# A windowed-attention query tile that reads 384 keys instead of 512

## The chip, the cores and the metric

The kernel runs on the 8 cores of one Trainium2 chip, every core with the same program on its own 256 query rows of the sequence; the cores exchange nothing. The metric is the device time of the slowest core, in microseconds (us). PE is TensorE, DVE is VectorE, ACT is ScalarE, POOL is GpSimd, and SP issues the DMAs.

## The reference

One decoder layer. A normalised input goes through one projection into two mixers, whose outputs are joined, projected and followed by an MLP:

```
hn = rms_norm(h, attn_norm_gain);  qa, ka, va, qb, kb, vb = split(hn @ w_in)
qa, ka, qb, kb = rope(rms_norm(...))             # head width 64, first quarter rotated
oa = banded_attention(qa, ka, va, 127, sinks_a)  # mixer A: 8 query heads, 2 key heads
ob = dilated_attention(qb, kb, vb)               # mixer B: 8 heads, three dilated windows
h = h + concat(oa, ob) @ w_out
h = h + square(relu(rms_norm(h) @ w_up)) @ w_down
```

In mixer A query t sees the keys s with 0 <= t - s <= 127, and a learned sink joins its softmax denominator. Sequence 2048, width 1024, MLP width 4096, all in float32.

## The kernel before

**Which rows a core has.** Two cores share 512 consecutive positions, four *spans* (12 to 15) of 128. A core takes two of the four residues modulo 4 as its query rows, so it has 32 rows of each residue from each span. Its input is 11 tiles of 128 rows (`TILE_SPANS`). Tiles 0 and 1 are its own rows, one residue each, spans 12 to 15 in order. Tile 2 holds span 11, tiles 3 and 4 the other core's residues of spans 12 to 15; tiles 5 to 10 are older rows, for mixer B alone. For mixer A the own rows are cut across: its first query tile (g = 0) is spans 12 and 13 of both residues, the second (g = 1) spans 14 and 15. The keys of mixer A lie transposed in `kT_a`, five tiles wide; its values lie in `v_a`, one 128-row block per tile, blocks 0 and 1 already in mixer A's order.

**Numbers.** Every float32 product of the projections and the MLP is made of three products of rounded halves (`hi*hi + hi*lo + lo*hi`), each a weight load and a matmul.

**Stages.** The projection runs in *chunks*, each one tile by 256 columns in two halves of 12 matmuls into one of two PSUM buffers (`proj_ps`); ACT reads the query or key part out of it (L748), DVE the values (`read_chunk`, L982), and PE may begin chunk c only when chunk c - 2 has been read. Mixer A's keys and values are the first five chunks. Then come four *units* of 13 chunks, each for two heads of mixer B and two of mixer A. Attention of a unit is put between later chunks as *items*: one head and one query tile. Mixer A has 16 items, four in each unit, the two of g = 0 first. A unit's steps are `score` (PE: queries by keys into `s_ps`; DVE adds the mask and takes the row minimum in `least`, L1048), `exp` (ACT, L778), `turn_p` (PE transposes the probabilities block by block, L1102; ACT or DVE copies them to `probsT`) and `values` (PE, L1196; DVE divides into `mix`). Unit 0 does its own mixer A items late in its chunks; units 1 to 3 do the mixer B items of the unit before, then their own mixer A items. The tail does the last mixer B items and the output projection, and a second block of code the MLP.

**Order.** `schedule()` writes one list of steps by hand. Every engine walks it and takes the steps that it has a part in, in order, and holds at a semaphore until its inputs are there. So an instruction that waits holds everything behind it on its engine. POOL does the weight scaling (`weigh`, L818: 128x1024 products, SBUF to SBUF) and the second half of the QK norm; it takes part in few steps and runs ahead of the list.

In an item of g = 0 mixer A reads three key blocks (`KEYS_A`: tiles 0, 2, 3), in one of g = 1 four (0, 1, 3, 4). `score_pieces` gives the runs of columns, in tiles, that make one PSUM bank; each run is two matmuls (two halves of the query). `values` makes one product for each block.

Of the kernel before, what the change touches and what calls it, by code (L numbers as in the profile page):

```python
# [5 lines left out]
P = 128  # L6
# [33 lines left out]
Q_TILES = 2  # L40
TILES = 11
LOCAL_TILES = 5
# [2 lines left out]


TILE_SPANS = (tuple(("first", s) for s in range(12, 16)), tuple(("second", s) for s in range(12, 16)),
              (("other", 11), ("own", 11)), (("other", 13), ("other", 12)), (("other", 14), ("other", 15))) + tuple(
                  tuple((r, s) for s in range(4 * k, 4 * k + 4)) for r in ("first", "second") for k in range(3))
TOK = Q_TILES * P  # L50
HALF = P // 2
# [3 lines left out]
KEYS_B = tuple(tuple(range(5 + 3 * g, 8 + 3 * g)) + (g, 1 - g, 2, 3, 4) for g in range(Q_TILES))  # L55


KEYS_A = tuple(tuple(range(g + 1)) + (2 + g, 3 + g) for g in range(Q_TILES))

UNITS = HEADS_B // 2  # L60
ITEMS = 8
# [66 lines left out]
def score_pieces(gi):  # L128

    _, group, _, g = item(gi)  # L130
    if group == "a":
        return [[(0, g + 1), (2 + g, 2)]]
    return [[(5 + 3 * g, 3), (g, 1)], [(1, 4)] if g == 0 else [(0, 1), (2, 3)]]


# [97 lines left out]
def turn_group(kind, u, t0, b=0):  # L233

    return [("turn_qk", GROUP_AT[kind, u, t0], b)]
# [6 lines left out]
def schedule():  # L242
# [20 lines left out]
    for u in range(UNITS):  # L263
        g = gaps[u]
        norms = {5 if u == 0 else 6: ("q", u, 0), 18 if u == 0 else 13: ("k_b", u, 0), 21 + (u + 1 == UNITS): ("k_b", u, 4)}
        if u == 0:
            for at, j in zip((2, 4, 6, 9, 11, 13), range(TURNED, TILES)):
                g[at].append(("x_split", j))
                g[at + 1].append(("squares", j))
            g[0] += [("piece", 4), ("read", CHUNKS_A - 1), ("norm", 0)]  # L270
            g[1] += [("piece", 5), ("norm_root", 0), ("norm", 1)]
            g[2].insert(0, ("norm_root", 1))
            for at, b in ((8, 4), (16, 5)):
                g[at].append(("x_var", b))
                g[at + 1].append(("x_root", b))
                g[at + 2].append(("x_end", b))
            g[13] += [("weigh", 6), ("weigh", 7)]
            g[9] += turn_group("k_a", 0, 0)
            g[11] += turn_group("k_a", 0, 3)
            g[14].insert(0, *turn_group("q", 0, 0, 1))  # L280
            spread(g, 17, 25, attention_beats(items(0, "a")))
        else:
            before = u - 1
            norms[1] = ("k_b", before, 8)
            g[1] += turn_group("k_b", before, 0)
            g[3] += turn_group("k_b", before, 4)
            g[0] += [("piece", 4 + 4 * u + b) for b in range(2)]
            g[12 + (u + 1 == UNITS)] += turn_group("q", u, 0, 1)
            beats = attention_beats(items(before, "b") + items(u, "a"))
            spread(g, 8, halves - 1, beats)  # L290
            g[8] += turn_group("k_b", before, 8)
        for at, group in norms.items():
            g[at].insert(0 if u or at < 18 else len(g[at]), ("norm", GROUP_AT[group]))
            if u == 0 and at == 5:
                g[6].append(("norm_root", GROUP_AT[group]))
            elif u and at == 6:
                g[8].append(("norm_root", GROUP_AT[group]))
            else:
                g[at + 1].insert(0, ("norm_root", GROUP_AT[group]))
        if u + 1 < UNITS:  # L300
            for k, at in enumerate((18, 19, 20)):
                g[at].append(("weigh", 8 + 4 * u + k))
            gaps[u + 1][4].append(("weigh", 11 + 4 * u))
            g[25] += turn_group("q", u, 0)
            for k in range(2):
                g[((17, 19) if u == 0 else (3, 12))[k]].append(("piece", 6 + 4 * u + k))
        else:
            for m in range(OUT_PIECES):
                g[7 + 2 * m].append(("piece", IN_PIECES + m))
            g[20] += turn_group("q", u, 0)  # L310
            g[22] += turn_group("k_b", u, 0)
            g[24] += [("turn_m", t, 0) for t in range(Q_TILES)]
        for k in range(halves):
            c = CHUNKS_A + CHUNKS_U * u + k // 2
            steps += [("chunk", c, k % 2)] + [("read", c)] * (k % 2 and c >= LATE_READS) + g[k]
# [35 lines left out]
def split_phase(nc, x, x_columns, positions, attn_gain, w_in, w_out, mlp_gain, w_up, w_down, head_consts, own_mask,  # L351
# [12 lines left out]
    with ExitStack() as ctx:  # L364
# [18 lines left out]

        qT = sb("qT", [P, 4, 2, TOK], F32R)
        v_b = sb("v_b", [P, 2, TILES, P])
        v_a = sb("v_a", [P, LOCAL_TILES, P])
        own_rows = sb("own_mask_rows", [P, BANK])
        near = sb("near_mask_rows", [P, NEAR_W], BF16)
        a_rows = sb("a_mask_rows", [P, a_mask.shape[1]], BF16)
# [55 lines left out]
        s_done, s_read = sem("s_done"), sem("s_read")  # L445
        sink_in, exp_done = sem("sink_in"), sem("exp_done")
        pv_done, den_done, o_read = sem("pv_done"), sem("den_done"), sem("o_read")
        out_done, own_landed, h_ready, hg_ready = sem("out_done"), sem("own_landed"), sem("h_ready"), sem("hg_ready")
        block = ctx.enter_context(nc.Block())

# [134 lines left out]
        def pieces_by_run(gi):  # L585

            out = []
            for runs in score_pieces(gi):
                col, bank = 0, []
                for t, n in runs:  # L590
                    bank.append((col, t, n))
                    col += n * P
                out.append((bank, col))
            return out

# [8 lines left out]
        def key_columns(gi, t, n):  # L604

            u, group, e, _ = item(gi)
            if group == "b":
                return kT_b[:, e, t * P:(t + n) * P]
            keys = kT_a[:, u // 2, :]
            if t >= Q_TILES:  # L610
                return keys[:, t * P:(t + n) * P]
            halves = keys[:, 0:TOK].rearrange("p (t h q) -> p h t q", t=Q_TILES, h=2)
            return halves[:, t] if n == 1 else halves

        @block.sync
        def _(sp):
# [264 lines left out]
        def _(dve):  # L881
# [103 lines left out]
            def constants():  # L985
# [6 lines left out]
                nc.vector.tensor_tensor(gains[:, 0:2, ROTATED:], gains[:, 0:2, ROTATED:], gains[:, 2:4, ROTATED:], ALU.mult)  # L992
                nc.vector.tensor_scalar(neg_sink, neg_sink, -1.0, None, ALU.mult).then_inc(consts_ready, 1)

            def norm(n):
                heads = GROUPS[n][3] * (4 if GROUPS[n][0] == "q" else 2)
                ss, var = (t[:, n % NORMS, 0:heads] for t in (g_ss, g_var))
                kind, _, t0, _ = GROUPS[n]
                first = raw_slot(kind, t0)
                qk = raw[:, first:first + heads, :]  # L1000
                dve.wait_ge(raw_out, group_chunk(n) + 1)

                wait(dve, g_link, n)

                wait(dve, qk_ready, n - NORMS + 1)
                if n == 0:

                    dve.wait_ge(rope_done, 1)
                nc.vector.tensor_tensor(sq[:, 0:heads, :], qk, qk, ALU.mult).then_inc(g_sq_done, 1)
                dve.wait_ge(g_sq_done, n + 1)  # L1010
                nc.vector.tensor_reduce(ss, sq[:, 0:heads, :], AX.X, ALU.add).then_inc(g_link, 1)
                dve.wait_ge(g_link, n + 1)
                nc.vector.tensor_scalar(var, ss, 1.0 / HD, EPS, ALU.mult, ALU.add).then_inc(g_var_done, 1)
# [58 lines left out]
            def residual(t):  # L1072

                dve.wait_ge(own_landed, 16 * (Q_TILES + 1))
                for c in range(D // 512):
# [4 lines left out]
                    nc.vector.tensor_tensor(hg[t][:, cols], h[:, t, cols], mlp_gain_row[:, cols], ALU.mult) \  # L1080
                        .then_inc(hg_ready, 1)

            does = {"angles": angles, "scale": scale_begun, "begin": begin_piece, "piece": split_piece, "squares": sum_squares, "x_split": split_x, "x_var": x_variance, "x_end": x_inverse, "read": read_chunk, "constants": constants, "norm": norm,
                    "turn_qk": turn_qk, "score": least, "turn_p": turn_p, "values": values, "h": residual}
            for s in steps:
                if s[0] in does:
# [5 lines left out]
        def _(pe):  # L1092
# [65 lines left out]
            def score(gi, k):  # L1158
# [16 lines left out]
                wait(pe, s_read, sp - 1)  # L1175
                for col, t, n in pieces_by_run(gi)[k][0]:
                    for part in range(2):
                        ins = nc.tensor.matmul(s_ps[:, sp % 2, col:col + n * P], qT[:, head, part, g * P:(g + 1) * P],
                                               key_columns(gi, t, n), start=(part == 0), stop=(part == 1))
                ins.then_inc(s_done, 1)  # L1180

# [4 lines left out]
            def values(gi, k):  # L1186
                u, group, e, g = item(gi)
                groups = in_blocks(keys_of(gi))
                if k == 0:
                    pe.wait_ge(v_out, kv_chunks((last_chunk("kv_b", u) if group == "b" else last_chunk("kv_a", 0)) + 1))  # L1190
                    wait(pe, o_read, gi - 1)
                freed(pe, ("turn_p", gi, k))
                for b, t in enumerate(groups[k]):
                    head = e if group == "b" else u // 2
# [340 lines left out]
def neg_masks(times):  # L1535
# [2 lines left out]
    import numpy as np  # L1538

    tiles_b = np.asarray(times).reshape(TILES, P)  # L1540
    halves = tiles_b[0:Q_TILES].reshape(Q_TILES, 2, HALF)
    tiles_a = np.concatenate([halves.transpose(1, 0, 2).reshape(Q_TILES, P), tiles_b[Q_TILES:LOCAL_TILES]])

    def rows(queries, keys, count):
        dist = queries[:, None] - keys[None]
# [12 lines left out]
    own, near = ([rows(tiles_b[g], tiles_b[list(KEYS_B[g][k:k + BLOCKS])].reshape(-1), count) for g in range(Q_TILES)]  # L1558
                 for k, count in ((0, patterns_b), (BLOCKS, others_b)))
    assert np.array_equal(*own)  # L1560
    a = np.concatenate([rows(tiles_a[g], tiles_a[list(KEYS_A[g])].reshape(-1), window_a) for g in range(Q_TILES)], axis=1)
    return own[0], np.concatenate(near, axis=1), a


# [69 lines left out]
```

## Time and profile before

| | |
|---|---|
| three runs | 502.73 us (median), 501.02, 516.06 |
| the profiled execution | 501.88 us |
| its slowest core, core 0, first to last instruction | 500.1 us |
| the other seven cores | 496.7 to 499.0 us |
| PE matmul | 483.1 us busy, 97% |
| DVE, ACT, POOL | 305.6 us (61%), 241.0 us (48%), 131.0 us (26%) |

A busy share is the share of the span in which the engine ran an instruction; matmuls overlap, so a matmul's own duration (about 280 ns for 256 columns) is not what it adds to the chain. What it adds is the distance to the start of the next one. The 1.8 us between core 0's span and the time of the execution lie outside the instructions.

### The profile page before, as it was taken

What the parts mean: (1) busy time and instruction counts of PE and PEld (TensorE: products, weight loads), DVE (VectorE), ACT (ScalarE), POOL (GpSimd) and SP (SyncE); (2) the same over time, 40 slices, a digit from 0 to 9 for tenths busy, and PEclk for the clock granted to TensorE, in tenths of its full rate; (3) what the DMA queues carried; (4) which work ended last, traced back from release to release, by engine and by line L of the source; (5) the groups of instructions that cost most, each with busy time, mean ns of one, the idle gap of its engine ahead of it and who ended that gap; (6) DMA issues with size and microseconds to landing.
All of it is one profiled execution on the core that took longest, in us unless ns stands there. A gap on an engine that the chain in (4) does not pass through costs nothing. (4 is left out here: it accounts for less than half of the span.)

```text
span 500.1 us, 9246 instructions; the slowest of 8 cores (496.7 to 500.1 us)
## 1 busy us (share of the span) xinstructions
PE 483.1 (97%) x3513; PEld 455.0 (91%) x3513; DVE 305.6 (61%) x590; ACT 241.0 (48%) x457; POOL 131.0 (26%) x280
## 2 busy tenths in 40 slices
PE   6999798999999999999999999999999999999996
PEld 6989798999999999999999898878899988999885
DVE  5587766787348673488767547283555455554554
ACT  3566743645326543446555343273544455444550
POOL 0487947572534542336303200000000000000000
PEclk9899989999999999999999999999999999999999
DMA  6934921211003010023220321284555555456622
GB/s 143 359 116 164 317 92 64 85 43 43 1 2 103 26 43 1 1 85 128 85 85 1 129 84 42 107 258 165 187 169 185 198 190 186 170 189 197 191 97 84
DMA packets 17756, 60.22 MB, mean 120 GB/s; under 512 B 2224, under 2 KB 2480, under 8 KB 17712
## 3 DMA queue, kind: packets, MB, share of 16 engines
q1 hardware_dynamic: 17712, 59.63, 35.6%
q8 instruction: 28, 0.46, 0.4%
q14 instruction: 16, 0.13, 0.1%
HBM read 58.57 MB, written 1.05 MB: 119 GB/s over the span
## 5 line engine op out<-in xcount | busy, mean ns | idle before, releaser
L1143 PE MATMUL proj_ps<-w_hi,xT_hi 128*128 128x256 f32 x456 | 133.8, 294 | 1.9 <-DVE w_lo L924 1.1
L1145 PE MATMUL proj_ps<-w_hi,xT_lo 128*128 128x256 f32 x456 | 129.6, 284 | 0.0
L1144 PE MATMUL proj_ps<-w_lo,xT_hi 128*128 128x256 f32 x456 | 129.5, 284 | 0.0
L1143 PEld LDWEIGHTS proj_ps<-w_hi,xT_hi 128*128 128x128 f32 x456 | 87.7, 192 | 3.0 <-DVE w_lo L924 1.4
L1144 PEld LDWEIGHTS proj_ps<-w_lo,xT_hi 128*128 128x128 f32 x456 | 87.8, 193 | 0.1
L1145 PEld LDWEIGHTS proj_ps<-w_hi,xT_lo 128*128 128x128 f32 x456 | 87.7, 192 | 0.0
L1393 ACT ACTIVATE relu<-up_ps 128x256 f32<-128x256 f32 x28 | 10.8, 386 | 82.2 <-PE up_ps L1271 82.2
L1428 DVE CAST hidden_hi<-hidden 128x256 fp32r<-128x256 f32 x28 | 8.2, 293 | 66.5 <-ACT hidden L1395 66.5
L748 ACT ACTIVATE own_rows<-proj_ps,x_inv 128x128 f32<-128x128 f32 (+1 forms) x57 | 21.7, 381 | 52.8 <-PE proj_ps L1145 49.2
L1408 DVE TENSOR_TENSOR w_lo<-w_stage,w_hi 128x1024 fp32r<-128x1024 f32 x33 | 39.3, 1223 | 3.2 <-ACT w_hi L1374 3.2
L1102 PE MATMUL t_ps<-ident,probs 128*128 128x128 f32 x216 | 33.3, 277 | 4.0 <-DMA probs<-x_in 2.3
L818 POOL TENSOR_TENSOR w_stage<-w_stage,attn_gains 128x1024 f32<-128x1024 f32 (+1 forms) x18 | 33.2, 1861 | 12.2 <-DMA w_stage<-w_in_in 12.2
L847 POOL TENSOR_TENSOR g_tmp<-g_root 128x8 f32<-128x8 f32 (+2 forms) x18 | 4.6, 253 | 113.8 <-ACT g_root L757 113.6
L1271 PE MATMUL up_ps<-xT_hi,w_lo 128*128 128x256 f32 x120 | 33.9, 282 | 0.0
L1270 PE MATMUL up_ps<-xT_lo,w_hi 128*128 128x256 f32 x120 | 33.9, 282 | 0.0
L1269 PE MATMUL up_ps<-xT_hi,w_hi 128*128 128x256 f32 x120 | 33.9, 282 | 0.0
L1374 ACT ACTIVATE w_hi<-w_stage 128x1024 fp32r<-128x1024 f32 x33 | 33.3, 1044 | 0.2 <-DMA w_stage<-w_down_in 0.2
L778 ACT ACTIVATE probs<-probs,neg_max 128x1024 f32<-128x1024 f32 (+2 forms) x32 | 29.0, 905 | 8.5 <-DVE neg_max L1048 8.5
L1196 PEld LDWEIGHTS up_ps<-v_b,probsT 128*128 128x128 f32 x256 | 31.8, 192 | 0.4
L1196 PE MATMUL up_ps<-v_b,probsT 128*128 128x64 f32 x256 | 32.1, 268 | 0.0
L924 DVE TENSOR_TENSOR w_lo<-w_stage,w_hi 128x1024 fp32r<-128x1024 f32 (+1 forms) x22 | 25.9, 1186 | 9.6 <-ACT w_hi L697 9.1
L982 DVE TENSOR_SCALAR v_b<-proj_ps,x_inv 128x128 f32<-128x128 f32 x44 | 15.4, 349 | 25.0 <-ACT own_rows L748 24.5
(222 smaller groups left out, 1151.4 us busy)
## 6 DMA issues: line engine op xcount, KB each, us to landing
w_stage<-w_up_in SPq DMA_DIRECT2D x32, 512.0 KB, 4.3
w_stage<-w_down_in SPq DMA_DIRECT2D x32, 512.0 KB, 3.3
w_stage<-w_in_in SPq DMA_DIRECT2D x16, 512.0 KB, 4.8
w_stage<-w_out_in SPq DMA_DIRECT2D x8, 512.0 KB, 3.3
probs<-x_in SPq DMA_DIRECT2D x6, 512.0 KB, 8.9
mix<-x_in SPq DMA_DIRECT2D x4, 512.0 KB, 10.8
w_stage<-w_in_in SPq DMA_DIRECT2D x4, 256.0 KB, 7.1
v_b<-x_columns_in SPq DMA_DIRECT2D x2, 512.0 KB, 7.1
```

What stands on the lines that cost most here:

```text
L778: nc.scalar.activation(row, row, ACT.Exp, scale=-1.0, bias=neg_max[:, gi % PROBS, last:last + 1], accum_out=den[:, gi % DENS:gi % DENS + 1 ...
L818: nc.gpsimd.tensor_tensor(blocks, blocks, by, ALU.mult).then_inc(w_scaled, 1)
L1102: ins = nc.tensor.transpose(t_ps[:, tu % 2, k, :], rows[:, (first + k) * P:(first + k + 1) * P], ident[:])
L1143: nc.tensor.matmul(out, xT_hi[:, t, k, :], hi[:, :, k, :], start=(k == 0), stop=False)
L1144: nc.tensor.matmul(out, xT_hi[:, t, k, :], lo[:, :, k, :], start=False, stop=False)
L1145: ins = nc.tensor.matmul(out, xT_lo[:, t, k, :], hi[:, :, k, :], start=False, stop=(k == KT - 1))
L1196: ins = nc.tensor.matmul(o_ps[:, gi % 2, 0:HD], pT[:, p_slot[gi, k], b * P:(b + 1) * P], v, start=(k + b == 0), stop=(k == len(groups) - 1 ...
L1269: nc.tensor.matmul(out, w_hi[:, k, :], rows_hi[:, :, k, :], start=(k == 0), stop=False)
L1270: nc.tensor.matmul(out, w_hi[:, k, :], rows_lo[:, :, k, :], start=False, stop=False)
L1271: ins = nc.tensor.matmul(out, w_lo[:, k, :], rows_hi[:, :, k, :], start=False, stop=(k == KT - 1))
L1374: nc.scalar.activation(weights(n)[0], stage[:, k % STAGES_2, :], ACT.Copy).then_inc(w_hi_done, 1)
L1408: nc.vector.tensor_tensor(lo, stage[:, k % STAGES_2, :], hi.bitcast(F32), ALU.subtract).then_inc(w_lo_done, 1)
```

## The change

Items of g = 1 read three blocks, spans 13 to 15 of the own rows and spans 13 to 15 of the others. Tile 3 now holds the others' span 12 before span 13, so that spans 13 to 15 of the others are the 192 columns from the middle of tile 3 to the end of tile 4, and the own 192 keys are columns 32 to 127 of tiles 0 and 1. A 128-key block is now made of pieces of old blocks, so DVE copies values once into two new blocks of `v_a` (5 and 6): four copies of 32 rows and two of 64 rows, by 128 columns. They stand after gap 14 of unit 0 in the list (`regroup`), and PE waits for them ahead of the first values of g = 1. The mask of mixer A becomes 768 columns wide instead of 896.

```
 TILE_SPANS = ...
-              (("other", 11), ("own", 11)), (("other", 13), ("other", 12)), (("other", 14), ("other", 15))) + tuple(
+              (("other", 11), ("own", 11)), (("other", 12), ("other", 13)), (("other", 14), ("other", 15))) + tuple(
...
-KEYS_A = tuple(tuple(range(g + 1)) + (2 + g, 3 + g) for g in range(Q_TILES))
+KEYS_A = ((0, 2, 3), (5, 6, 4))
+BLOCKS_A = 7
+SPAN_KEYS = P // 4
...
-        return [[(0, g + 1), (2 + g, 2)]]
+        return [[(0, 1), (2, 2)] if g == 0 else [(0, 1.5), (3.5, 1.5)]]
...
             g[13] += [("weigh", 6), ("weigh", 7)]
+            g[14].append(("regroup",))
...
-        v_a = sb("v_a", [P, LOCAL_TILES, P])
+        v_a = sb("v_a", [P, BLOCKS_A, P])
...
             if t >= Q_TILES:
-                return keys[:, t * P:(t + n) * P]
-            halves = keys[:, 0:TOK].rearrange("p (t h q) -> p h t q", t=Q_TILES, h=2)
-            return halves[:, t] if n == 1 else halves
+                return keys[:, int(t * P):int((t + n) * P)]
+            own = keys[:, 0:TOK].rearrange("p (t q) -> p t q", t=Q_TILES)
+            return own[:, :, 0:HALF] if n == 1 else own[:, :, SPAN_KEYS:]
...
+            def regroup():
+
+                dve.wait_ge(v_out, LOCAL_TILES)
+                parts = [(5, 0, 0, 1, 1), (5, 1, 1, 0, 1), (5, 2, 1, 1, 1), (5, 3, 0, 3, 1), (6, 0, 1, 2, 2), (6, 2, 3, 2, 2)]
+                for to, at, block, begin, spans in parts:
+                    nc.vector.tensor_copy(v_a[SPAN_KEYS * at:SPAN_KEYS * (at + spans), to, :],
+                                          v_a[SPAN_KEYS * begin:SPAN_KEYS * (begin + spans), block, :]).then_inc(regrouped, 1)
...
                     wait(pe, o_read, gi - 1)
+                    if group == "a" and g == 1:
+                        pe.wait_ge(regrouped, 6)
```

On PE, in unit 1, the end of the mixer B items and the mixer A items, without the projection matmuls between them (left out); `t_ps<-probs` is `turn_p`, `s_ps<-kT_a` a score, `up_ps<-v_b` or `v_a` the values. Before:

```order
L1196 MATMUL up_ps<-v_b,probsT 128x64 x4
L1102 MATMUL t_ps<-ident,probs 128x128 x3
L1178 MATMUL s_ps<-kT_a,qT 128x256 x4
...
L1196 MATMUL up_ps<-v_a,probsT 128x64 x3
L1102 MATMUL t_ps<-ident,probs 128x128 x4
...
L1196 MATMUL up_ps<-v_a,probsT 128x64 x4
```

and now:

```order
L1211 MATMUL up_ps<-v_b,probsT 128x64 x4
L1115 MATMUL t_ps<-ident,probs 128x128 x3
L1191 MATMUL s_ps<-kT_a,qT 128x192 x4
...
L1211 MATMUL up_ps<-v_a,probsT 128x64 x3
L1115 MATMUL t_ps<-ident,probs 128x128 x3
...
L1211 MATMUL up_ps<-v_a,probsT 128x64 x3
```

Each item of g = 1 has one transpose and one value product less, and its four score matmuls are 192 columns wide; nothing changes place.

On DVE, in unit 0, from the queries' last split (`qT`) over the reads of chunks 12 and 13 (`v_b`) to the first item's mask and minimum (the instruction from `s_ps` and `a_mask_rows`). Before:

```order
L1020 TENSOR_TENSOR qT<-t_ps,qT 64x256 x4
L982 TENSOR_SCALAR v_b<-proj_ps,x_inv 128x128
L940 TENSOR_SCALAR x_var<-x_ss 128x3
L982 TENSOR_SCALAR v_b<-proj_ps,x_inv 128x128
L1038 COPY probs<-head_rows 128x1
L1048 ISA probs,neg_max<-s_ps,a_mask_rows,head_rows 128x384
```

and now:

```order
L1033 TENSOR_TENSOR qT<-t_ps,qT 64x256 x4
L1005 COPY v_a<-v_a 32x128 x4
L1005 COPY v_a<-v_a 64x128 x2
L987 TENSOR_SCALAR v_b<-proj_ps,x_inv 128x128
L945 TENSOR_SCALAR x_var<-x_ss 128x3
L987 TENSOR_SCALAR v_b<-proj_ps,x_inv 128x128
L1051 COPY probs<-head_rows 128x1
L1061 ISA probs,neg_max<-s_ps,a_mask_rows,head_rows 128x384
```

The six copies stand ahead of the read of chunk 12.

## Rows read from the trace of the kernel before

**Rows 1.** The page: busy time of the engines.
```profile
PE 483.1 (97%) x3513; PEld 455.0 (91%) x3513; DVE 305.6 (61%) x590; ACT 241.0 (48%) x457; POOL 131.0 (26%) x280
```

**Rows 2.** Timeline of PE, unit 1: start, length (us), instruction.
```profile
126.70 0.70 PE L1178 MATMUL s_ps<-kT_a,qT 128*128 128x128 f32 x4
127.24 0.28 PE L1143 MATMUL proj_ps<-w_hi,xT_hi 128*128 128x256 f32 x1
...
133.67 0.50 PE L1102 MATMUL t_ps<-ident,probs 128*128 128x128 f32 x3
133.93 0.72 PE L1178 MATMUL s_ps<-kT_a,qT 128*128 128x256 f32 x4
134.49 0.28 PE L1143 MATMUL proj_ps<-w_hi,xT_hi 128*128 128x256 f32 x1
...
139.02 0.78 PE L1196 MATMUL up_ps<-v_a,probsT 128*128 128x64 f32 x6
139.63 0.61 PE L1102 MATMUL t_ps<-ident,probs 128*128 128x128 f32 x4
140.00 0.36 PE L1143 MATMUL proj_ps<-w_hi,xT_hi 128*128 128x256 f32 x1
...
144.00 1.00 PE L1196 MATMUL up_ps<-v_a,probsT 128*128 128x64 f32 x8
144.81 0.36 PE L1143 MATMUL proj_ps<-w_hi,xT_hi 128*128 128x256 f32 x1
```

**Rows 3.** Timeline of PE, unit 0: chunk 14 begins; a wait.
```profile
69.54 0.28 PE L1143 MATMUL proj_ps<-w_hi,xT_hi 128*128 128x256 f32 x1
...
77.92 0.66 PE L1102 MATMUL t_ps<-ident,probs 128*128 128x128 f32 x4 [1.65 <-ACT probs L778]
```

**Rows 4.** Timeline of DVE, unit 0; in brackets idle time and what ended it.
```profile
64.60 1.73 DVE L1020 TENSOR_TENSOR qT<-t_ps,qT 64x256 fp32r<-64x256 f32 x4 [3.24 <-ACT qT L765]
66.37 0.35 DVE L982 TENSOR_SCALAR v_b<-proj_ps,x_inv 128x128 f32<-128x128 f32 x1
66.63 0.98 DVE L940 TENSOR_SCALAR x_var<-x_ss 128x3 f32<-128x3 f32 x1
69.21 0.35 DVE L982 TENSOR_SCALAR v_b<-proj_ps,x_inv 128x128 f32<-128x128 f32 x1 [1.60 <-ACT own_rows L748]
69.48 0.14 DVE L1038 COPY probs<-head_rows 128x1 f32<-128x1 f32 x1
69.54 0.61 DVE L1048 CUSTOM_DVE_ANT_0 probs<-s_ps,a_mask_rows,head_rows 128x384 f32<-128x384 f32 x1
...
74.02 0.74 DVE L1048 CUSTOM_DVE_ANT_0 probs<-s_ps,a_mask_rows,head_rows 128x512 f32<-128x512 f32 x1
```

**Rows 5.** Timeline of ACT, unit 0: an exponential of g = 0 and one of g = 1.
```profile
70.19 0.62 ACT L778 ACTIVATE probs<-probs,neg_max 128x385 f32<-128x385 f32 x1 [0.68 <-DVE neg_max L1048]
...
77.06 0.71 ACT L778 ACTIVATE probs<-probs,neg_max 128x513 f32<-128x513 f32 x1
```

**Rows 6.** Timeline of POOL, unit 0: three weight scalings in a row.
```profile
63.84 5.62 POOL L818 TENSOR_TENSOR w_stage<-w_stage,attn_gains 128x1024 f32<-128x1024 f32 x3 [1.35 <-DMA w_stage<-w_in_in]
```

**Rows 7.** Timeline of all engines at 29 to 35 us: POOL and DVE.
```profile
29.69 4.82 POOL L818 TENSOR_TENSOR w_stage<-w_stage,attn_gains 128x1024 f32<-128x1024 f32 x2
...
32.21 0.54 DVE L989 TENSOR_SCALAR head_rows<-head_rows 128x64 f32<-128x64 f32 x2
32.78 1.84 DVE L992 TENSOR_TENSOR head_rows<-head_rows 128x96 f32<-128x96 f32 x1
```

**Rows 8.** Timeline of PE, unit 3: a transpose of `mix`, the next wait.
```profile
270.25 1.03 PE L1102 MATMUL t_ps<-ident,mix 128*128 128x128 f32 x8
...
276.71 1.28 PE L1178 MATMUL s_ps<-kT_b,qT 128*128 128x384 f32 x6 [0.59 <-DVE kT_b L1020]
```

**Rows 9.** Busy time by stretch: length, PE, PEld, DVE, ACT, POOL, PE's granted clock.
```profile
59.20:62.50 3.30, 0.16 (x2) 0.00 (x0) 1.72 (x3) 0.90 (x1) 3.06 (x7) 1.00 0.98 322
63.40:66.70 3.30, 3.30 (x18) 3.30 (x17) 2.02 (x6) 2.54 (x6) 2.86 (x2) 0.50 0.37 153
```

More of the change, by code:

```diff
@@ L447, in split_phase @@
         pv_done, den_done, o_read = sem("pv_done"), sem("den_done"), sem("o_read")
+        regrouped = sem("regrouped")
         out_done, own_landed, h_ready, hg_ready = sem("out_done"), sem("own_landed"), sem("h_ready"), sem("hg_ready")
@@ L591, in pieces_by_run @@
                     bank.append((col, t, n))
-                    col += n * P
+                    col += int(n * P)
                 out.append((bank, col))
@@ L1081, in residual @@
                         .then_inc(hg_ready, 1)
-            does = {"angles": angles, "scale": scale_begun, "begin": begin_piece, "piece": split_piece, "squares": sum_squares, "x_split": split_x, "x_var": x_variance, "x_end": x_inverse, "read": read_chunk, "constants": constants, "norm": norm,
+            does = {"angles": angles, "scale": scale_begun, "begin": begin_piece, "piece": split_piece, "squares": sum_squares, "x_split": split_x, "x_var": x_variance, "x_end": x_inverse, "read": read_chunk, "constants": constants, "regroup": regroup, "norm": norm,
                     "turn_qk": turn_qk, "score": least, "turn_p": turn_p, "values": values, "h": residual}
@@ L1177, in score @@
                     for part in range(2):
-                        ins = nc.tensor.matmul(s_ps[:, sp % 2, col:col + n * P], qT[:, head, part, g * P:(g + 1) * P],
+                        ins = nc.tensor.matmul(s_ps[:, sp % 2, col:col + int(n * P)], qT[:, head, part, g * P:(g + 1) * P],
                                                key_columns(gi, t, n), start=(part == 0), stop=(part == 1))
@@ L1540, in neg_masks @@
     tiles_b = np.asarray(times).reshape(TILES, P)
-    halves = tiles_b[0:Q_TILES].reshape(Q_TILES, 2, HALF)
-    tiles_a = np.concatenate([halves.transpose(1, 0, 2).reshape(Q_TILES, P), tiles_b[Q_TILES:LOCAL_TILES]])
+    halves = tiles_b[0:Q_TILES].reshape(Q_TILES, 2, HALF).transpose(1, 0, 2).reshape(Q_TILES, P)
+    keys_a = (np.concatenate([halves[0], tiles_b[2], tiles_b[3]]),
+              np.concatenate([tiles_b[0, SPAN_KEYS:], tiles_b[1, SPAN_KEYS:], tiles_b[3, HALF:], tiles_b[4]]))
     def rows(queries, keys, count):
@@ L1560, in neg_masks @@
     assert np.array_equal(*own)
-    a = np.concatenate([rows(tiles_a[g], tiles_a[list(KEYS_A[g])].reshape(-1), window_a) for g in range(Q_TILES)], axis=1)
+    a = np.concatenate([rows(halves[g], keys_a[g], window_a) for g in range(Q_TILES)], axis=1)
     return own[0], np.concatenate(near, axis=1), a
```

## The prediction

> **What bounds the kernel now.** I read the page first, for the busy time of each engine. TensorE's matmuls cover 483.1 us, 97% of the span, the next engine, DVE, 61% [rows 1]. So the kernel is a chain of PE instructions with a few waits in it, and the question is what each edit does to PE's chain, and whether it moves one of the waits. Then I read PE's timeline and took, for each kind of instruction, the distance from its start to the start of what follows. That distance is its price on the chain; its own length is not, since matmuls overlap. Last I looked for the waits: in the timeline of unit 0 PE stands 1.65 us before the transposes of the first item of g = 1, until ACT's exponential is there [rows 3]; there is one more, of 0.59 us, in unit 3 [rows 8]. In between, through units 1 and 2, the view of waits has none for PE. So there every nanosecond taken from PE is taken from the end, and in unit 0 what is taken from the DVE and ACT chain ahead of the 1.65 us wait.
>
> **The change, part by part.** Eight items change, two in each unit.
>
> *One transpose less.* Four blocks: 139.63 to 140.00, 0.37 us; three blocks: 133.67 to 133.93, 0.26 us [rows 2]. Saving 0.11 us.
>
> *One value product less.* Four blocks (eight instructions, since a plain float32 product is two passes here): 144.00 to 144.81, 0.81 us; three blocks: 139.02 to 139.63, 0.61 us [rows 2]. Saving 0.20 us.
>
> *Score matmuls of 192 columns instead of 256.* Four of 256 take 133.93 to 134.49, 0.56 us, or 0.14 each; two of 128 and two of 256 take 126.70 to 127.24, 0.54 us [rows 2]. So halving two of them saved 0.02 us together, 0.01 each: something other than columns sets the price of a narrow matmul. No row has 192 columns. Bounds: nothing, if 192 cost what 256 cost; a quarter of 0.14, 0.035 each, if the price went by columns. I take 0.01, the row of the narrower form, or 0.04 for the four of an item; the bounds for an item are 0 and 0.14.
>
> The Trainium skill ("TensorE: Matmul & The Clock Gate", section "Back-to-back issue gap") gives a start-to-start distance that grows with the columns alone for a matmul by itself, columns / 2.4 + 2.5 ns; by it 192 columns would be 27 ns cheaper than 256, and an item 0.11 us. The same section says that in a stream of weight loads and matmuls both set the spacing, which is what the 0.54 us agrees with.
>
> Per item 0.11 + 0.20 + 0.04 = 0.35 us. The six items of units 1 to 3 lie on PE's chain: 2.10 us. The wait at 276.71 in unit 3 does not swallow its share: it is for a split of `kT_b` on DVE, which ACT starts only after the splits of the `mix` transposes at 270.25 on PE [rows 8], so it moves with PE. In unit 0 the score matmuls lie before the 1.65 us wait, and their 0.08 us is lost in it; transposes and values lie behind it: 2 x 0.31 = 0.62 us.
>
> *Narrower minimum and exponential.* DVE's instruction takes 0.61 us for 384 columns and 0.74 for 512 [rows 4], ACT's 0.62 and 0.71 [rows 5]. Both stand in the chain that ends the 1.65 us wait, once each for the first item of g = 1 (DVE at 74.02, then the QK norm's sums, ACT's roots and the exponential at 77.06). The wait ends 0.13 + 0.09 = 0.22 us earlier. Elsewhere they are hidden behind PE. The narrower copies to `probsT` are hidden too, and the smaller mask is a DMA at the start that nobody waits for then.
>
> Without the regrouping that is 2.10 + 0.62 + 0.22 = 2.94 us.
>
> *The six copies.* They stand on DVE behind the queries' split, which ends at 64.60 + 1.73 = 66.33 us, and ahead of the read of chunk 12. By their work alone they are cheap: the nearest DVE rows are 0.14 us (128x1) and 0.35 us (128x128 from PSUM) [rows 4], so six take 0.84 to 2.1 us, and DVE is idle for 1.60 us before 69.21. PE needs the read of chunk 12 when it begins chunk 14, at 69.54 [rows 3]. That cover would hide nearly all of it.
>
> But they are copies from SBUF to SBUF, and POOL is in the middle of three weight scalings that run from 63.84 to 69.46 [rows 6]. The row behind chunk 12's read shows what that does: a TENSOR_SCALAR on 128x3, SBUF to SBUF, which has almost nothing to do, started at 66.63 and lasted 0.98 us, to 67.61 [rows 4], and the second scaling's end is 63.84 + 2/3 x 5.62 = 67.59. The same near 32 us: POOL runs two scalings from 29.69 to 34.51; of three DVE instructions from 32.21 on the first two are through in 0.54 us, and the third lasts 1.84 us, to 34.62, just after POOL's end [rows 7]. So a waiting DVE instruction gets in when POOL's present one ends, perhaps with one more behind it, and then POOL has its turn. For the copies: the first is held from 66.37 to 67.6, perhaps the second slips in, and the rest wait for the third scaling, to 69.46. Then four (or five) copies at about 0.2 us, an estimate between 0.14 and 0.35: to 70.26. Then the read of chunk 12 (the next instruction starts 0.26 us later [rows 4]), the variance (0.1), the read of chunk 13 (0.27), the sink's copy (0.06), and the first minimum starts at 70.95 instead of 69.54: 1.41 us later.
>
> The Trainium skill ("SBUF — State Buffer", section "Who interferes with whom") states this as a rule, and it speaks against the change: a DVE copy in a 2-port mode and a GpSimd instruction share one port pair, and "Whoever issues first gets the shared pair for the whole instruction; the other **fully blocks**". The 0.98 us row agrees. By a reading in which the copies don't take part in it, the sum would be 2.94 us, all saved.
>
> Who is late then? PE's chunk 14 waits for the read of chunk 12, from 69.54 to about 70.6. The first exponential, and with it the next weight split on ACT and DVE, the second item's, and all up to the exponential at 77.06, follow the first minimum: on ACT and DVE that chain has no idle time to give (ACT's 0.68 us before 70.19 is a wait for this very minimum [rows 5]). So the wait of 77.92 ends 1.41 us later, less the 0.22: PE is held there in any case, so the stall at chunk 14 is not added to it, it is part of it. Cost of the regrouping: 1.41 us. Bounds: 0 (POOL doesn't hold them, or they run through between two scalings), and 2.7 (five of six wait for POOL's end, and each takes 0.35 us: 69.46 + 2.1 + 0.69 = 72.25). I take 1.41, because each hold in rows 4 and 7 ended with a scaling, and the third instruction in rows 7 did not pass one. PE's own new wait, for `regrouped`, is passed long before the first values of g = 1.
>
> **Sum.** 2.94 - 1.41 = 1.53 us: a span of 498.6 us, and 501.88 - 1.53 = 500.35 us for the execution, 0.3% less. The profiled execution lies between the two near runs shown (501.02 and 502.73); the median is 0.85 us above it, and 516.06 stands apart. I predict 500.4.
>
> **The rivals.**
>
> *The copies hide* (0.20): POOL doesn't get its turn between them, or they don't contend. Then all six are through by 68.5 at the latest, inside the idle 1.60 us: 501.88 - 2.94 = 498.9 us. For it: the second DVE instruction in rows 7 slipped in at once.
>
> *Slower, by the wait that the copies make* (0.08): PE stands at chunk 14 and again before the transposes, and the clock falls. The rows show 1.2 GHz from 63.40 to 66.70, after a stretch of 3.30 us in which PE was busy 0.16 [rows 9]. One more such stretch costs at most half of it, 1.65 us. With the copies at their upper bound that is 501.88 - 2.94 + 2.7 + 1.65 = 503.3 us; with such a stretch it is slower than before as soon as the copies cost over 1.29 us. Against it: the 1.65 us wait at 77.92 has no such stretch behind it now.
>
> *Narrow matmuls are cheaper than I take them* (0.08): by the skill's distance for columns alone, as a mechanism here: the price goes by columns, six items save 0.10 us more each. 501.88 - 1.53 - 0.60 = 499.75 us. The row with 128 columns speaks against it.
>
> *The saving of unit 3 is lost in its wait* (0.06): then 0.70 us less, 501.05 us.
>
> That the change doesn't do what it says is excluded by the instructions: three transposes, three products and 192 columns stand there in each item of g = 1.
>
> **How the numbers follow.** The forecast has the remaining 0.58. The time is its 500.4. The range: near runs lie within about 0.9 us of the profiled one, so the hiding case reaches down to 498.0, and the forecast with the dearer copies and the slower rival up to 503.0: 498.0 to 503.0. A measurement of this kernel can tell about 2%, 10 us, from no change; no case here comes near that on either side. Faster by over 2%: 0.02, within 2%: 0.96, slower by over 2%: 0.02.
>
> **What would show it.** In the profile after: transposes of 0.26 us and values of 0.61 us in every mixer A item; score groups of about 0.52 us. DVE's copies at about 66 us with one of over 1 us, and another about 1.9 us, each ending with a scaling of POOL; a wait of about 1 us on PE ahead of chunk 14, and the wait before the fourth set of transposes of unit 0 still there, ending at about 79.1 us on a core like core 0. There PE is 1.2 us later than now, at the end of unit 0 0.6 us, and by the MLP 1.5 us earlier. The prediction is wrong if the copies take 0.2 us each beside POOL, if a score group of 192 columns takes more than 0.56 us, or if a second stretch at 1.2 GHz follows.

## The result and the profile after

The changed kernel takes 501.52 us (median of 20 runs, 500.03 to 502.58), the kernel before 502.72 us (median of 20). Four of the 20 runs before were disturbed by a lower clock on a whole die; such runs stay out of every ratio and mean span here (not out of a median that stands as such), and without them the median before is 502.59 us. The ratio is 0.9979, 95% interval 0.997 to 0.9989: 1.05 us less, by the interval 0.55 to 1.51. The forecast was 500.4 us, from 1.53 us less than an execution of 501.88 us. So the sign is right, the forecast time is 1.12 us too low, and the forecast saving is nearly half as large again as the measured one.

The profiled execution of the changed kernel took 501.81 us. Its spans run from 495.5 (core 0) to 500.0 us (cores 1 and 7); the page is of core 1. This is its row of busy time, which answers to [rows 1]:

```profile
PE 481.7 (96%) x3489; PEld 453.3 (91%) x3489; DVE 308.3 (62%) x596; ACT 239.8 (48%) x457; POOL 130.2 (26%) x280
```

PE has 24 instructions fewer, DVE six more and 2.7 us more busy time, in which the time that an instruction is held by POOL (below) counts as busy. The timeline of PE in unit 1, core 1 (start, length, instruction), answers to [rows 2]:

```profile
138.35 0.50 PE L1115 MATMUL t_ps<-ident,probs 128*128 128x128 f32 x3
138.61 0.67 PE L1191 MATMUL s_ps<-kT_a,qT 128*128 128x192 f32 x4
139.12 0.30 PE L1156 MATMUL proj_ps<-w_hi,xT_hi 128*128 128x256 f32 x1
...
142.95 0.78 PE L1211 MATMUL up_ps<-v_a,probsT 128*128 128x64 f32 x6
143.57 0.50 PE L1115 MATMUL t_ps<-ident,probs 128*128 128x128 f32 x3
143.82 0.36 PE L1156 MATMUL proj_ps<-w_hi,xT_hi 128*128 128x256 f32 x1
```

Start to start, four scores of 192 columns take 0.51 us (0.56 before), the values 0.62 (0.81) and the transposes 0.25 (0.37). That is 0.36 us an item, where 0.35 was forecast.

Then unit 0. DVE and POOL on core 0, answering to [rows 4, 6]; the three rows of single copies are from narrow stretches, where a group begins anew:

```profile
62.51 1.73 DVE L1033 TENSOR_TENSOR qT<-t_ps,qT 64x256 fp32r<-64x256 f32 x4 [3.63 <-ACT qT L770]
64.27 0.98 DVE L1005 COPY v_a<-v_a 32x128 f32<-32x128 f32 x1
65.29 1.83 DVE L1005 COPY v_a<-v_a 32x128 f32<-32x128 f32 x1
67.14 0.22 DVE L1005 COPY v_a<-v_a 32x128 f32<-32x128 f32 x1
68.16 0.35 DVE L987 TENSOR_SCALAR v_b<-proj_ps,x_inv 128x128 f32<-128x128 f32 x1
68.82 0.61 DVE L1061 CUSTOM_DVE_ANT_0 probs<-s_ps,a_mask_rows,head_rows 128x384 f32<-128x384 f32 x1
...
73.31 0.61 DVE L1061 CUSTOM_DVE_ANT_0 probs<-s_ps,a_mask_rows,head_rows 128x384 f32<-128x384 f32 x1
...
61.43 5.60 POOL L823 TENSOR_TENSOR w_stage<-w_stage,attn_gains 128x1024 f32<-128x1024 f32 x3 [1.03 <-DMA w_stage<-w_in_in]
```

A third of POOL's 5.60 us is 1.87, so its scalings end at 63.30, 65.17 and 67.03. The first copy is held to 65.25, just behind the second scaling, the next one to 67.12, just behind the third; the other four take 0.22 us each. This is the picture of the prediction, with none slipping in. On core 1 it is another:

```profile
64.20 1.73 DVE L1033 TENSOR_TENSOR qT<-t_ps,qT 64x256 fp32r<-64x256 f32 x4 [3.23 <-ACT qT L770]
65.96 5.41 DVE L1005 COPY v_a<-v_a 32x128 f32<-32x128 f32 x6
71.40 0.35 DVE L987 TENSOR_SCALAR v_b<-proj_ps,x_inv 128x128 f32<-128x128 f32 x1
...
72.05 0.61 DVE L1061 CUSTOM_DVE_ANT_0 probs<-s_ps,a_mask_rows,head_rows 128x384 f32<-128x384 f32 x1
...
64.92 5.61 POOL L823 TENSOR_TENSOR w_stage<-w_stage,attn_gains 128x1024 f32<-128x1024 f32 x3 [2.83 <-DMA w_stage<-w_in_in]
```

Here the split ends at 65.93, in the first of the three scalings, so one copy more is held. Busy time of DVE by stretch, of the copies alone (length, busy time and count, granted clock, share of the DMA engines, GB/s), shows the first three one after another:

```profile
65.90:66.89 0.99, 0.93 (x1) 0.89 0.07 29
66.89:68.75 1.86, 1.83 (x2) 1.00 0.00 0
68.75:70.60 1.85, 1.82 (x1) 1.00 0.00 0
70.60:71.37 0.77, 0.67 (x4) 1.00 0.00 0
```

(A copy that touches the edge of a stretch is counted in both.) What PE sees of it answers to [rows 3]. The transposes shown are the fourth of unit 0 (those of the queries and of the two items of g = 0 stand ahead of them), the ones of the 1.65 us wait before. Core 0, then core 1:

```profile
68.77 0.35 PE L1156 MATMUL proj_ps<-w_hi,xT_hi 128*128 128x256 f32 x1 [1.14 <-DVE v_b L987]
...
76.96 0.55 PE L1115 MATMUL t_ps<-ident,probs 128*128 128x128 f32 x3 [1.49 <-ACT probs L783]
```

```profile
72.01 0.35 PE L1156 MATMUL proj_ps<-w_hi,xT_hi 128*128 128x256 f32 x1 [2.70 <-DVE v_b L987]
...
80.19 0.55 PE L1115 MATMUL t_ps<-ident,probs 128*128 128x128 f32 x3
```

Core 0 waits 1.14 us at chunk 14 and still 1.49 us at the fourth transposes. Core 1 waits 2.70 us at chunk 14 and then not at all, because its clock fell to 1.2 GHz (0.50 granted) behind the first wait (stretches of core 1: length, PE, PEld, DVE, ACT, POOL, granted clock; [rows 9] has those of before):

```profile
69.03:72.01 2.98, 0.28 (x3) 0.10 (x2) 2.85 (x8) 0.15 (x1) 1.50 (x1) 1.00 0.00 0
72.94:76.35 3.41, 3.41 (x19) 3.41 (x18) 2.22 (x7) 2.02 (x5) 0.00 (x0) 0.50 0.02 5
```

ACT's exponential of g = 1 (core 0), against [rows 5], and the wait of unit 3 (core 1), against [rows 8]:

```profile
76.21 0.61 ACT L783 ACTIVATE probs<-probs,neg_max 128x385 f32<-128x385 f32 x1
```

```profile
276.23 1.28 PE L1191 MATMUL s_ps<-kT_b,qT 128*128 128x384 f32 x6 [0.59 <-DVE kT_b L1033]
```

The first is 0.10 us shorter, as counted; the second wait is 0.59 us, as before, so it moved with PE and swallowed nothing.

**All eight cores.** To put the pieces in numbers I took three distances from the timelines of every core. The first is *unit 0*, on PE, from the transposes of unit 0's queries to the last value product of its last mixer A item, start to start. The second is *units 1 to 3*, from there to the scores of the last quarter of the mixer B items. The third is the *delay* of the first minimum: its start on DVE less the start of those same transposes, less the 7.00 us that lie between the two on most cores of the kernel before. In us, changed kernel:

| core | 0 | 1 | 2 | 3 | 4 | 5 | 6 | 7 |
|---|---|---|---|---|---|---|---|---|
| delay | 1.36 | 2.91 | 2.47 | 1.98 | 2.78 | 1.77 | 1.05 | 1.55 |
| unit 0 | 24.76 | 26.29 | 25.86 | 25.36 | 26.16 | 25.17 | 24.44 | 24.94 |
| unit 0 less delay | 23.40 | 23.38 | 23.39 | 23.38 | 23.38 | 23.40 | 23.39 | 23.39 |

Units 1 to 3 take 187.78 us on the mean (189.88 before): 2.10 less. Unit 0 less its delay was 24.28 to 24.30 on seven cores before, and is 23.39: 0.89 less. The delay is 1.98 on the mean, from 0.07. By these pieces the change is worth 2.10 + 0.89 - 1.91 = 1.08 us. What is left, up to unit 0 (59.8 to 63.4 us in the two profiles) and behind unit 3 (222.5 to 224.4), differs by some us from core to core in both kernels, and no term of the sum lies there.

The delay is not that of the copies alone. In the kernel before PE has a stretch at 1.2 GHz near 60 us on every core, 3.41 us long on seven of them; on core 6 it is 6.83 us long, and the delay there is 0.99.

### The profile page after: what moved, and what is told of

It reads as the page before. It is cut to its first block and busy times, and to the rows that moved or that the text cites. A ratio compares the mean times of both kernels' runs of the same rounds, so it can differ in the third digit from the quotient of the medians.

```text
span 500.0 us, 9212 instructions; the slowest of 8 cores (495.5 to 500.0 us)
## 1 busy us (share of the span) xinstructions
PE 481.7 (96%) x3489; PEld 453.3 (91%) x3489; DVE 308.3 (62%) x596; ACT 239.8 (48%) x457; POOL 130.2 (26%) x280
## 3 DMA queue, kind: packets, MB, share of 16 engines
HBM read 58.54 MB, written 1.05 MB: 119 GB/s over the span
## 5 line engine op out<-in xcount | busy, mean ns | idle before, releaser
L783 ACT ACTIVATE probs<-probs,neg_max 128x385 f32<-128x385 f32 (+1 forms) x32 | 28.1, 878 | 8.0 <-DVE neg_max L1061 8.0
```

## The experiments

The theory, A in the expectations: the saving is there as forecast, and the copies cost more than forecast because POOL holds them, longer on most cores than on core 0. Rivals are that the items save less than counted, that the 1.2 GHz stretch behind the new wait costs PE time, and that the copies cost by their own work on DVE, wherever POOL is. All kernels ran beside the kernel before, e1 to e4 on one chip and e5 to e7 on another, so what is compared across the two sets are differences from the kernel before. The column on spans is the change of the mean span of all cores over all runs, which moves less by chance than the slowest core; its standard error is 0.13 to 0.23 us. Five runs of e1 and four of e3 count, 8 to 12 of the others. All ratios are within 2% of 1.

| | median, before | ratio, 95% interval | mean span |
|---|---|---|---|
| e1_no_copies | 499.42, 502.02 | 0.9944, 0.9926 to 0.9961 | -2.79 |
| e2_copies_alone | 504.48, 502.02 | 1.0041, 1.0027 to 1.0056 | +2.16 |
| e3_copies_on_act | 499.95, 502.02 | 0.9955, 0.9937 to 0.9972 | -2.64 |
| e4_copies_late | 500.58, 502.02 | 0.9974, 0.9960 to 0.9988 | -1.96 |
| e5_warm_pe | 500.47, 501.51 | 0.9980, 0.9966 to 0.9993 | -0.92 |
| e6_pool_waits | 499.99, 501.51 | 0.9964, 0.9945 to 0.9982 | -1.88 |
| e7_changed_again | 500.98, 501.51 | 0.9982, 0.9963 to 1.0001 | -0.94 |

**e1_no_copies.** The changed kernel without the six copies and the wait for them.

```
-            g[14].append(("regroup",))
-KEYS_A = ((0, 2, 3), (5, 6, 4))
+KEYS_A = ((0, 2, 3), (1, 3, 4))
-                    if group == "a" and g == 1:
-                        pe.wait_ge(regrouped, 6)
```

> The six copies and the wait for them are left out; the second query tile's values are read from the old blocks 1, 3 and 4, so this run's output is not the layer's. Theory (the copies are what took half of the gain): 2.9 us less than before, a ratio of 0.994, and PE's start of chunk 14 without a wait. Rival (the copies cost little, and fewer PE instructions bring less than their distances say): about what the changed kernel gave, a ratio of 0.998.

DVE on core 3:

```profile
64.09 0.35 DVE L986 TENSOR_SCALAR v_b<-proj_ps,x_inv 128x128 f32<-128x128 f32 x1
64.36 0.47 DVE L944 TENSOR_SCALAR x_var<-x_ss 128x3 f32<-128x3 f32 x1
66.95 0.35 DVE L986 TENSOR_SCALAR v_b<-proj_ps,x_inv 128x128 f32<-128x128 f32 x1 [2.12 <-ACT own_rows L752]
```

The idle time ahead of chunk 13's read is back, and PE begins chunk 14 without a wait. The delay is 0.02 us or less on seven cores and -1.49 on the eighth, core 4, the only one whose granted clock does not fall to 1.2 GHz near 60 us (1.00 from 55 to 66 us); unit 0 less the delay is 23.38 to 23.39, and units 1 to 3 take 187.79. The mean span falls by 2.79 us, where 2.94 was forecast for the change without its copies. Against e7, the changed kernel itself, the copies cost 1.85 us (standard error 0.23). The rival's 0.998 lies outside the interval.

**e2_copies_alone.** The kernel before, with the copies into two blocks that nothing reads, and PE's wait for them.

```
+BLOCKS_A = 7
+SPAN_KEYS = P // 4
+            g[14].append(("regroup",))
-        v_a = sb("v_a", [P, LOCAL_TILES, P])
+        v_a = sb("v_a", [P, BLOCKS_A, P])
+            def regroup():
...
+                    if group == "a" and g == 1:
+                        pe.wait_ge(regrouped, 6)
```

> The kernel before, with the six copies added in the same place of the list and written to two blocks that nobody reads; all 512 keys stay. Theory: 1.4 to 2.2 us more than before, a ratio of 1.003 to 1.004, with two or three of the copies lasting until a weight scaling on POOL ends, and on some cores one more stretch at 1.2 GHz. Rival: within 0.3 us of before, 0.9994 to 1.0006.

DVE on core 3, the slowest:

```profile
63.64 1.73 DVE L1033 TENSOR_TENSOR qT<-t_ps,qT 64x256 fp32r<-64x256 f32 x4 [2.96 <-ACT qT L770]
65.40 4.38 DVE L1005 COPY v_a<-v_a 32x128 f32<-32x128 f32 x6
69.81 0.35 DVE L987 TENSOR_SCALAR v_b<-proj_ps,x_inv 128x128 f32<-128x128 f32 x1
```

The delays are 0.97 to 2.52 us, 1.94 on the mean. Units 1 to 3 take 189.89, as before. On the clock one more thing came out. On cores 0, 2 and 3 unit 0 less its delay is 25.79 us, on the others 24.28 to 24.29. These three have a 1.2 GHz stretch behind the wait at the fourth transposes; core 3 of the kernel before, with 25.79 too, is the only one there. PE's wait on that core of the kernel before, and stretches of core 3 there and of core 3 of this kernel:

```profile
75.08 0.66 PE L1102 MATMUL t_ps<-ident,probs 128*128 128x128 f32 x4 [1.66 <-ACT probs L778]
...
76.36:79.77 3.41, 3.41 (x18) 3.41 (x17) 3.34 (x7) 0.69 (x3) 3.18 (x6) 0.50 0.41 132
```

```profile
79.55:82.96 3.41, 3.41 (x18) 3.41 (x17) 2.88 (x6) 1.28 (x4) 3.09 (x7) 0.50 0.26 56
```

So such a stretch costs 1.50 us when no wait follows it. The 2.16 us by which the mean span grows are thus not the price of the copies alone: in the profiled executions the delay grows by 1.87 us on the mean, and two more cores of eight have such a stretch, 0.38 us on the mean.

**e3_copies_on_act.** The copies on ACT instead of DVE, right behind ACT's read of chunk 12.

```
-            g[14].append(("regroup",))
...
+    steps.insert(steps.index(("read", 12)) + 1, ("regroup",))
...
+                act.wait_ge(v_out, LOCAL_TILES)
...
+                    nc.scalar.activation(dst, src, ACT.Copy).then_inc(regrouped, 1)
```

> The changed kernel with the six copies on ACT, behind its read of chunk 12, instead of on DVE. Theory (it is the meeting of DVE and POOL, not the copying): six copies of about 0.35 us each beside POOL's scalings, none held, hidden in ACT's idle time before chunk 13's read, and the time of the kernel without copies, a ratio of 0.994. Rival (copying anywhere in this place costs, or copying costs nothing): a ratio of 0.998, as the changed kernel.

ACT on core 4, where two of POOL's scalings run from 65.13 to 68.88:

```profile
65.42 1.97 ACT L762 ACTIVATE v_a<-v_a 32x128 f32<-32x128 f32 x6
69.09 0.37 ACT L753 ACTIVATE own_rows<-proj_ps,x_inv 128x128 f32<-128x128 f32 x1 [1.71 <-PE proj_ps L1158]
...
65.13 3.75 POOL L831 TENSOR_TENSOR w_stage<-w_stage,attn_gains 128x1024 f32<-128x1024 f32 x2 [0.42 <-DMA w_stage<-w_in_in]
```

Six copies in 1.97 us beside POOL, none held, and ACT still idle for 1.71 us behind them. The delay is 0.12 us on the mean. It runs from -0.79 to 1.14, but with the clock: on cores 1 and 4 (0.89 and 1.14) the stretch at 1.2 GHz near 60 us is 6.83 us long. Core 0 has no such stretch, and ACT's read of chunk 13 follows the copies at once there (65.26 us, after their end at 65.24): its delay is -0.79, where the core without a stretch in e1 has -1.49. So ACT's idle time seems to hide the copies only where PE is slow ahead of it; about 0.7 us, an estimate from these two cores, is their price otherwise. Even so, on the mean, the same data moved at the same place costs almost nothing on the other engine: the price in the changed kernel is POOL's hold on DVE, and e6 below shows the same from the other side. By the mean spans this kernel is 1.70 us faster than the changed kernel (e7) and 2.64 us faster than the one before.

**e4_copies_late.** The copies on DVE, ahead of the split of weight piece 7, behind POOL's three scalings.

```
-            g[14].append(("regroup",))
+    steps.insert(steps.index(("piece", 7)), ("regroup",))
```

> The changed kernel with the copies still on DVE, moved down the list to just ahead of the split of weight piece 7, where DVE waits 1.5 us for ACT and POOL runs the short instructions of a norm. Theory: each copy held 0.2 to 1.0 us at most, hidden in that wait, a ratio of 0.994 to 0.996. Rival: 0.998, as the changed kernel.

Core 0: DVE, POOL and PE.

```profile
78.24 2.62 DVE L1005 COPY v_a<-v_a 32x128 f32<-32x128 f32 x6
...
84.81 1.31 DVE L1026 TENSOR_SCALAR g_var<-g_ss 128x8 f32<-128x8 f32 x1
...
84.20 3.75 POOL L823 TENSOR_TENSOR w_stage<-w_stage,attn_gains 128x1024 f32<-128x1024 f32 x2
...
87.13 0.85 PE L1211 MATMUL up_ps<-v_a,probsT 128*128 128x64 f32 x6 [0.36 <-ACT probsT L792]
```

The six copies take 2.62 us beside POOL's QK norm. That moves DVE's later work, so that a 128x8 instruction of the QK norm falls under a scaling and lasts 1.31 us (0.17 in the changed kernel); ACT's next steps wait for it, and PE waits 0.36 us for ACT. Unit 0 less the delay is 23.97, that is 0.58 more than e1. By the mean spans (-1.96 against -2.79 in e1) nearly half of the copies' price comes back by another way. The ratio, 0.9974, misses the theory's 0.994 to 0.996 for that reason and lies near the rival's 0.998.

**e5_warm_pe.** The changed kernel, with ten products that nobody reads on PE ahead of chunk 14.

```
+    steps.insert(steps.index(("chunk", 14, 0)), ("warm", 10))
```

> The changed kernel with ten transposes of the identity on PE ahead of chunk 14 (1.1 us, into a PSUM buffer that is not yet in use), so that PE works through most of the wait that the copies make. Theory A (the cost is the delay of DVE's chain to the wait before the first transposes of g = 1; a stretch at 1.2 GHz in between only makes PE late for a wait that it would have in any case): no further stretch at 1.2 GHz around 70 us on most cores, and yet the same time as the changed kernel, and unit 0 as long, 1.0 to 2.9 us over the kernel without copies. Theory B (the stretches at 1.2 GHz are part of the cost): 0.5 to 1.5 us less than the changed kernel, a ratio of 0.995 to 0.997.

PE on core 2, then a stretch there, which answers to 72.94 to 76.35 above:

```profile
65.63 1.25 PE L1251 MATMUL up_ps<-ident 128*128 128x128 f32 x10
68.88 0.36 PE L1157 MATMUL proj_ps<-w_hi,xT_hi 128*128 128x256 f32 x1 [1.99 <-DVE v_b L988]
...
77.06 0.55 PE L1116 MATMUL t_ps<-ident,probs 128*128 128x128 f32 x3 [1.49 <-ACT probs L784]
```

```profile
70.28:73.70 3.42, 3.42 (x32) 3.42 (x31) 2.37 (x7) 1.92 (x5) 0.00 (x0) 1.00 0.12 14
```

The 1.2 GHz stretch near 70 us, on four cores of the changed kernel, is gone on seven cores of eight, and the wait at the fourth transposes is there on all seven, 1.47 to 1.49 us on six of them and 1.26 us on the seventh. Unit 0 less the delay is 23.38 to 23.40, with the stretch (changed kernel) or without it (here). The time is that of the changed kernel (mean span -0.92 against -0.94), as theory A has it. On the eighth core the split ends before POOL's first scaling begins: three copies get through and three are held (1.81, 1.82 and 1.82 us). The delay is 4.33 us, PE stands idle for 4.53 us, the stretch is 6.83 us long, and there it costs 0.63 us.

**e6_pool_waits.** POOL waits for the copies before it scales piece 7.

```
+                if w == 7:
+                    pool.wait_ge(regrouped, 6)
```

> The changed kernel with POOL waiting for the copies ahead of weight piece 7's scaling; the copies stay on DVE and in their place. Theory A (the number of scalings that get between the copies sets the cost): the first copy is held until the running scaling ends, the other five take 0.2 to 0.25 us each, chunk 14 starts with no wait or a short one, and the time is that of the copies on ACT, a ratio of 0.994 to 0.996. Rival (six copies at this place cost by their own work, or POOL's later scalings are then missed further on): 0.998 or more.

DVE and POOL on core 4:

```profile
63.88 1.48 DVE L1007 COPY v_a<-v_a 32x128 f32<-32x128 f32 x6
65.39 0.35 DVE L989 TENSOR_SCALAR v_b<-proj_ps,x_inv 128x128 f32<-128x128 f32 x1
65.66 1.70 DVE L947 TENSOR_SCALAR x_var<-x_ss 128x3 f32<-128x3 f32 x1
...
61.26 1.90 POOL L825 TENSOR_TENSOR w_stage<-w_stage,attn_gains 128x1024 f32<-128x1024 f32 x1 [1.26 <-DMA w_stage<-w_in_in]
65.44 3.75 POOL L825 TENSOR_TENSOR w_stage<-w_stage,attn_gains 128x1024 f32<-128x1024 f32 x2 [2.28 <-DVE v_a L1007]
```

On DVE, at the old place, the six copies take 1.48 us, 0.25 each, once POOL stands still. The rival by DVE's own work falls with that. Then the hold moves one step on: POOL starts at 65.44, and the variance on 128x3, 0.16 us in the changed kernel, lasts 1.70. The delay is 0.53 to 1.48 us, 0.73 on the mean, and about half of the copies' price is won back. The ratio, 0.9964, is just above the theory's 0.994 to 0.996 for that reason.

**e7_changed_again.** The changed kernel itself, in the company of e5 and e6.

> The changed kernel itself, beside the two above on the same chip: a ratio of 0.998, with two or three copies held on every core and unit 0 1.0 to 2.9 us longer than without copies. If the hold depends on where the scalings stand when the copies come, the cores will have other holds than in the first profile.

The mean span is 0.94 us below the kernel before. The delays differ from those of the first profile on every core (0.57 to 2.17 us, 1.58 on the mean), so it is not the core that decides but where DVE's split happens to end against POOL's scalings. Two copies are held on seven cores and one on core 3, whose delay is the 0.57: the expected 1.0 us at least was missed there. Unit 0 less the delay is again 23.38 to 23.40 on all eight.

## Why the prediction was wrong

*Transposes, values, scores, 0.35 an item.* Right: 0.36 by the rows, and 2.10 us over units 1 to 3, the forecast number. Taking 192 columns at the price of the narrow form was right (0.05 an item against 0.04): the price doesn't go by columns, and that rival falls.

*Unit 0, 0.62 + 0.22 us.* Right: 0.89 without the delay, in every profile with 384 keys but that of e4 and one core of e5.

*The wait in unit 3.* Right, it moved along with PE.

*The six copies, 1.41 us.* This is the step that failed, by its size. The mechanism held: each held copy lasts to the end of one of POOL's scalings, and a copy that isn't held takes 0.22 us where I had taken 0.2. On core 0 of the changed kernel the delay is 1.36 us. The Trainium skill ("SBUF — State Buffer", section "Who interferes with whom") has the rule that the later of the two waits for the whole instruction of the other; the held copies (1.83 us behind scalings of 1.87) agree. But I worked the size out on the one core of [rows 4, 6], and it goes by where the split ends. On six cores it ends in the second of three scalings, as there, two copies are held, and the delay is 1.05 to 2.47 us, by how much of that scaling is left. On cores 1 and 4 it ends in the first, a third copy is held, and the delay is 2.91 and 2.78 us, more than my upper bound of 2.7. The mean is 1.98; in the other profiled executions with the copies at this place it is 1.94 (e2), 2.17 (e5) and 1.58 (e7). By the mean spans the copies cost 1.85 us (e7 less e1), and 2.16 us in e2 with the stretches named there. With 1.98 in place of 1.41 the sum is 0.96 us less than before, and 1.05 was measured. By its interval, 0.55 to 1.51, the time alone would barely exclude 1.53; it is the delays and e1 that show the term.

*The base.* This term was off too, and in the time it weighs more. Of the 1.12 us between 500.4 and 501.52, 0.71 is that the profiled execution was faster than the median of the runs before (501.88 against 502.59); the saving makes the rest. I had named that difference and left it in, so the forecast took 1.53 us from one execution, while the result is the median of twenty.

*The rival by the clock.* The clock did fall behind the wait at chunk 14, on four cores. It cost nothing, because PE stands before the fourth transposes anyway until ACT's exponential is there, and the 1.2 GHz stretch only used up that wait (core 1 above; e5). The first half of the rival's mechanism was right, and its price was not. A second stretch at 1.2 GHz stood among my signs of being wrong; it came, but what was wrong was the size of the copies' hold.

*What I didn't see.* [Rows 3] and [rows 9] showed no 1.2 GHz stretch behind the 1.65 us wait, but they are of one core. On the profiles with 512 keys (before and e2) that wait was followed by one on 4 of the 14 cores that had the wait, at 1.50 us each; on those with 384 keys, where it is 0.16 us shorter, on none of 47. That the shorter wait is the reason wasn't tried.

## What to carry to other kernels

An SBUF copy on DVE beside GpSimd costs by where it falls in GpSimd's instructions, up to one of them for each copy that is held, so it should be priced over all cores and phases, not on the one that the page shows. Moving it to ScalarE kept nearly the whole gain (e3, 0.9955, thanks to idle time there), while moving it in time on DVE, or making POOL wait for it, handed part of the hold to the next instruction (e4, e6). A wait behind the edit pays for a stretch at a lower clock before it, as far as the wait reaches (1.49 us here); where no wait follows, the same stretch of 3.41 us costs its full 1.50 us. And a forecast of a time should start from the median of the runs rather than from one execution: the base moved this one by 0.71 us, the worst term by 0.57.

## What the runs showed of the hardware

DVE and POOL took turns: of several DVE copies queued behind each other (0.22 us of work each) only one got through between two of POOL's scalings, so that the first three took 0.93, 1.83 and 1.82 us one after another on core 1 of the changed kernel, and three in a row 1.81, 1.82 and 1.82 on core 5 of e5. An instruction with almost nothing to do is held just as long (128x3, 1.70 us in e6; 128x8, 1.31 us in e4). ACT's copies of the same data were not held (0.30 to 0.31 us each beside the scalings in e3).
